# A two-block first group in the first gated layer, and another order of the modulation rows

**Profile.** One profiled execution on the slowest core, in us unless ns is written; L12 is line 12 of the kernel. 1 busy time (PEld: TensorE's weight loads), 2 busy tenths in 40 slices (PEclk: granted clock), 3 DMA queues, 4 the chain that ended last, 5 costly groups with the idle time before them and its releaser, 6 DMA issues.

```text
span 2059.9 us, 25718 instructions
## 1 busy us (share of the span) xinstructions
PE 1948.4 (95%) x9378; PEld 1631.1 (79%) x9378; DVE 1038.9 (50%) x1563; ACT 834.6 (41%) x1276; POOL 838.0 (41%) x414
## 2 busy tenths in 40 slices
PE   4999999999989999888999999999888989999998
PEld 2999999999978875556788888877745767888886
DVE  4879877567456225954313112577985353121123
ACT  4425243334354135652442224437555454232231
POOL 1347565556324321523344454433522324443432
PEclk8999999999999999889999999999989999999999
DMA  8134343443212120003222332332311212232321
GB/s 348 59 126 142 129 160 117 150 148 120 91 62 82 61 71 31 11 1 107 82 92 91 102 106 86 104 113 76 107 63 42 82 42 85 98 112 82 112 82 61
DMA packets 53486, 197.66 MB, mean 96 GB/s; under 512 B 6320, under 2 KB 7056, under 8 KB 51600
## 3 DMA queue, kind: packets, MB, share of 16 engines
q1 hardware_dynamic: 52240, 191.47, 27.4%
q10 hardware_dynamic: 1152, 4.92, 0.7%
HBM read 194.27 MB, written 2.10 MB: 95 GB/s over the span
## 4 chain that ended last, share of the span: by engine, by line
PE 60%; issue 17%; DVE 10%; POOL 6%; ACT 4%; DMA 2%; SPq 0%; POOLq 0%; DVEq 0%; ACTq 0%
PE ps L2271 27%; PE ps L2400 13%; PE ps L2437 8%; POOL wlo L649 6%; PE ps L2285 2%; DMA ada_f<-ada_p 1%; PE ps L2626 1%; PE ps L2258 1%; PE ps L2259 1%; PE ps L2260 1%; PE ps L2698 1%; PE ps L2617 1%; PE ps L2774 1%; DVE ada_prod L1408 1%; PE ps L2799 1%
## 5 line engine op out<-in xcount | busy, mean ns | idle before, releaser
L649 POOL TENSOR_TENSOR wlo<-raw,whi 128x1024 fp32r<-128x1024 f32 x244 | 604.5, 2488 | 997.6 <-ACT whi L702 973.6
L702 ACT ACTIVATE whi<-raw 128x1024 fp32r<-128x1024 f32 x244 | 253.4, 1053 | 289.8 <-PE ps L2271 198.1
L2271 PE MATMUL ps<-h_hi,whi 128*128 128x512 f32 (+2 forms) x992 | 362.2, 379 | 4.3 <-DVE act_a L1565 1.7
L2271 PE MATMUL ps<-h_hi,wlo 128*128 128x512 f32 (+2 forms) x992 | 359.6, 377 | 0.0
L2271 PE MATMUL ps<-h_lo,whi 128*128 128x512 f32 (+2 forms) x992 | 359.0, 376 | 0.0
L2271 PEld LDWEIGHTS ps<-h_hi,whi 128*128 128x128 f32 x992 | 182.7, 188 | 43.0 <-issue 8.1
L656 POOL TENSOR_TENSOR wlo<-raw,whi 128x512 fp32r<-128x512 f32 x108 | 160.3, 1498 | 136.5 <-ACT whi L870 136.1
L2271 PEld LDWEIGHTS ps<-h_lo,whi 128*128 128x128 f32 x992 | 182.3, 188 | 33.4 <-issue 1.0
L2271 PEld LDWEIGHTS ps<-h_hi,wlo 128*128 128x128 f32 x992 | 182.5, 188 | 32.6
L2271 PE MATMUL ps<-g_hi,whi 128*128 128x512 f32 x432 | 168.0, 389 | 0.0
L2271 PE MATMUL ps<-g_lo,whi 128*128 128x512 f32 x432 | 168.0, 389 | 0.0
(11 more groups left out here) (464 smaller groups left out, 3683.0 us busy)
## 6 DMA issues: line engine op xcount, KB each, us to landing
raw<-panels SPq DMA_DIRECT2D x280, 512.0 KB, 3.7
ada_w<-ada_t SPq DMA_DIRECT2D x56, 512.0 KB, 4.1
ada_f<-ada_p SPq DMA_DIRECT2D x8, 1024.0 KB, 19.0
x_lat<-x_t SPq DMA_DIRECT2D x1, 2048.0 KB, 8.1
out<-x_lat SPq DMA_DIRECT2D x8, 256.0 KB, 2.2
x_ctx<-ctx_t SPq DMA_DIRECT2D x1, 1024.0 KB, 10.2
cond_b<-cond SPq DMA_DIRECT2D x1, 1024.0 KB, 21.8
x_ctx<-mem_t ACTq DMA_DIRECT2D x1, 1024.0 KB, 4.8
```

Source lines behind the costliest of these rows:

```text
L649: pool.tensor_tensor(wlo[:, sl], raw[:, sl], whi[:, sl].bitcast(f32), ALU.subtract).then_inc(lo_done, 1)
L702: act.activation(whi[:, sl], raw[:, sl], ACT.Copy).then_inc(hi_done, 1)
L2271: ins = pe.matmul(bank(banks + b, n), wt[:, w], a[:, at_(kc, c0):at_(kc, c0) + n], start=kc == 0 and j == 0, stop=kc == n_k - 1 and j == 2)
```

**Old kernel.**

| what | value |
|---|---|
| time, median of 3 runs | 2064.55 us (2061.88 to 2066.39) |
| profiled execution, its own time | 2061.67 us |
| span of its profile | 2059.9 us |
| TensorE busy (matmul) | 1948.4 us, 95% of the span |
| VectorE busy | 1038.9 us, 50% |
| ScalarE busy | 834.6 us, 41% |
| GpSimd busy | 838.0 us, 41% |
| mean granted TensorE clock | 0.973 of full speed |

**Computes.**

```python
D_MODEL, SEQ, CTX_LEN, D_FF, N_MOD = 1024, 512, 256, 2816, 9

def swiglu(h, w1, w3, w2):
    return (jax.nn.silu(h @ w1) * (h @ w3)) @ w2
...
m_l = jnp.split(cond_lat @ ada_w[i] + ada_b[i], N_MOD, axis=-1)
m_c = jnp.split(cond_ctx @ ada_w[i] + ada_b[i], N_MOD, axis=-1)
x = x + 0.5 * m_l[2][:, None, :] * swiglu(modulate(rms_norm(x, norm1_w[i]), m_l[0], m_l[1]),
                                            ffn1_w1[i], ffn1_w3[i], ffn1_w2[i])
ctx = ctx + 0.5 * m_c[2][:, None, :] * swiglu(modulate(rms_norm(ctx, norm1_w[i]), m_c[0], m_c[1]),
                                                ffn1_w1[i], ffn1_w3[i], ffn1_w2[i])
```

**Modification.** The sizes of the groups go from 4, 4, 4, 4, 2, 4 to 2, 4, 4, 4, 4, 4: two blocks become pair blocks, and the first down stage is half as long, the fifth twice. The eight first modulation rows (16 to 23) are now shared out as four for each plain block in the bookkeeping; in VectorE's list, rows 16, 17, 18 stay around the first two blocks, and the other five follow the second block, ahead of three of the four `token_low`. The later rows are two for each pair block and four for each of the down stages 1 and 2 (before, 1 to 3). SyncE issues three modulation loads, panels 4 to 7, then five modulation loads.

```diff
-L1_SIZES = (4, 4, 4, 4, 2, 4)
+L1_SIZES = (2, 4, 4, 4, 4, 4)
...
-    _c = 2 if _s[0] != "d" else 4 if 1 <= _s[1] <= 3 else 0
+    _c = 4 if _s[0] == "f" else 2 if _s[0] == "m" else 4 if 1 <= _s[1] <= 2 else 0
...
-            for p in range(2 * L1_SIZES[0]):
+            for k in range(3):
+                ada_load(ADA_PE + k)
+            for p in range(L1_DOWN[0] + 4):
                 first_panel(p)
-                for k in {3: (0, 1, 2), 5: (3, 4), 7: (5, 6)}.get(p, ()):
-                    ada_load(ADA_PE + k)
-            first_panel(L1_DOWN[0])
-            first_panel(L1_DOWN[0] + 1)
-            ada_load(ADA_PE + 7)
-            first_panel(L1_DOWN[0] + 2)
-            first_panel(L1_DOWN[0] + 3)
+            for k in range(3, 8):
+                ada_load(ADA_PE + k)
...
                 token_low(0)
                 ada_chunk(a + 2)
                 first_output(1)
-                token_low(1)
-                ada_chunk(a + 3)
-                token_low(2)
-                ada_chunk(a + 4)
-                first_output(2)
-                token_low(3)
-                ada_chunk(a + 5)
-                first_output(3)
-                ada_chunk(a + 6)
-                ada_chunk(a + 7)
+                for k in range(3, 8):
+                    ada_chunk(a + k)
                 dve.wait_ge(ada_used, ada_rows(24))
                 add_bias((2, 3), 2)
                 for r in range(2):
                     link(dve.tensor_scalar(gates[:, r * KC:(r + 1) * KC], mod(r, 2), 0.5, None, ALU.mult))
+                token_low(1)
+                token_low(2)
+                token_low(3)
                 for e in range(2):
```

**Effect.** The kernel now needs 1.0% more time.

| | before | after |
|---|---|---|
| time, median | 2063.72 us (4 runs) | 2086.05 us (4 runs, 2084.09 to 2087.06) |
| ratio to before | | 1.0104 (1.0092 to 1.0116) |
| span of the profile | 2059.9 us | 2085.3 us |
| first plain matmul to first pair-block matmul | 44.53 to 152.54: 108.0 us | 45.78 to 130.64: 84.9 us |
| first plain matmul to ScalarE's root behind the layer | 44.53 to 572.83: 528.3 us | 45.78 to 596.10: 550.3 us |

The kernel is 22.3 us slower by the medians; the ratio puts it at 21.5 us. From there to the end of the layer it lost 22.0 us, so the loss lies in the first gated layer.

The account below looks back on a forecast made before the run. TensorE was taken to bound the first layer. Pair blocks starting at 126.4 instead of 152.2, with 45.7 us moved behind, gave +20 us, plus perhaps 1.5 for slow matmuls: 2086 us forecast, between 2078 and 2092.

Parts of the forecast that it names:

- the sum: First layer: pair-block start 126.4 plus 45.7 us of matmuls moved behind it, less the old start 152.2, gives +20 us.
- The gain of the pair blocks: First layer on TensorE: two plain blocks turned into pair blocks save 24 matmuls, 4.2 us.
- The two waits: TensorE at the first group's end: 11 us for block 1's low part, then 19 us for outputs 0 and 1.
- a list of 25 us of VectorE's work: Chunks, low parts, biases, gates, t4, weight sums and two outputs owed after block 1: 23 us, 25 with GpSimd's slowing.
- The mis-sized term: Slower first matmuls after each TensorE wait, 0.62 us a pair against 0.51 in steady work, add perhaps 1.5 us.
- The other way out: VectorE's chain mostly hidden in its idle time before the third and fourth block; 4.2 us gained, 2061 us; faster 0.04.
- Operations slowed by GpSimd: VectorE's list behind the second block: GpSimd slows it from 23 us to 25.

**Why the prediction was right.**

**The direction and the size were right.** Forecast were 2086 us (2078 to 2092) and 94 in 100 for slower; 2086.05 us was measured, 22.3 us more than before. That the two agree to 0.1 us is luck, since the four executions spread over 3 us and some errors of the sum, told below, cancel; that the sum comes out within 2 us is not. The main cause of the slowdown is that the first group, cut from four plain blocks to two, is too short to cover the work that VectorE has to do before the first residual adds, with the loads and roundings in that chain. TensorE waited 9.9 us for the low part of the second block and 17.6 us for outputs 0 and 1 in the first down stage, where it had waited 3.8 and 0.2 us. These 23.5 us more of waits, and about 3 us more of slow matmuls behind them, less the 4.2 us of matmuls saved and a wait of 0.9 us that is gone from a later group, make 21.6 us; the layer lost 22.0 us in the trace.

**The gain of the pair blocks.** Forecast were 24 matmuls less, 4.2 us. The count of matmuls fell by 24, from 9378 to 9354, and the steady layer kept its pace (537 in 93 us in both traces). The gain is real; the waits with the slow matmuls cost about six times as much. The forecast had left out one more gain: the fifth group, of two blocks before and four now, had a wait of 0.9 us ahead of its down stage, and it is gone.

**The two waits.** The forecast derived 11 and 19 us, from TensorE out of work at 82 us, VectorE's second block done at 93, and a list of 25 us of VectorE's work behind it. The trace has 9.9 and 17.6 us. Less the 1.25 us by which this execution began the layer later, TensorE was out of work at 82.2 and the second block done at 92.1, and the list took 26.1 us. The list was a sum of durations from one trace in another order, and held to about 1 us. The sum went by the end of that list, and rightly so, but the forecast did not say what this means: the two waits are one debt. TensorE may start the third down panel (d = 2) only when VectorE's list ends, so that the first wait has no price of its own. Where the first wait was filled with repeated matmuls down to 1.57 us, d = 2 started 73.95 us after the first plain matmul, against 73.81.

**The mis-sized term** was that of the slow matmuls, "perhaps 1.5" us for both waits. It was priced by the first pair of matmuls behind the 3.8 us wait of before, 0.62 us against 0.51, but the pairs that follow are slower. For the same reason the forecast read "about 2 us" of waiting for outputs 0 and 1 in the kernel before, where the idle time is 0.18 us and the other 1.7 us are slow matmuls; its sum did not rest on that. The rows of before:

```profile
124.40 0.84 PE L2437 MATMUL ps<-g_hi,wlo 128*128 128x384 f32 x2
...
135.80 0.59 PE L2437 MATMUL ps<-g_hi,whi 128*128 128x384 f32 x2 [0.18 <-DVE x_ctx L1573]
```

In the kernel after, the 48 matmuls from d = 2 to the pair block took 11.05 us, where 0.1733 us each gives 8.3: 2.7 us were lost behind the second wait alone, at a granted clock of 0.50. The 2.2 us lost behind the first wait (36 matmuls in 8.5 us instead of 6.2) vanish in the second. The page "TensorE: Matmul & The Clock Gate" of the Trainium skill, section "Why this matters for your kernels", says that idle gaps between bursts of matmuls send the clock back to the lower level. The traces agree: behind idle times of 9.9 and 17.6 us it was 0.50. With both waits partly filled by repeated matmuls it was 0.50 behind 3.10 us and 1.00 behind 1.57 us.

**The other way out did not happen.** It was that VectorE's work would mostly fit into its own idle time, leaving the 4.2 us as a gain and a time of 2061 us. VectorE had no idle time to give: from 93.26 to 119.4 us it did not idle once.

**What the cost is made of.** With the eight modulation rows' products cut to 32 of 1024 columns, the changed kernel took 2075.96 us and the kernel before 2058.74. So the change costs 17.2 us without them and 22.3 with them (17.8 and 21.5 us by each run's ratio to the kernel before, measured beside it); the products are 4 to 5 us of it. With three of the small rows and the three low parts of the token differences moved ahead of the second block's output as well, the kernel took 2070.60 us, 5.4 less, and the second wait was gone: what stands in VectorE's list behind the second block does set that wait. The first wait grew in its place, from 7.8 to 15.7 us. With the new sizes and an order close to the old it took 2087.62 us, so the order of the modulation rows is not the cause. How the remaining 11 to 12 us (2070.60 against 2058.74, or the ratios 1.0028 against 0.9974) divide between the loads' round trips, the token differences and the operations that GpSimd holds up was not isolated.

**Operations slowed by GpSimd** were in the forecast as 2 us and carried about 3: the first product behind the second block took 3.39 us and the last 2.16 instead of 1.23. The page "SBUF — State Buffer" of the Trainium skill, section "Who interferes with whom", says that a VectorE operation with two inputs in SBUF and a GpSimd operation that reads SBUF exclude each other for a whole instruction. The traces agree: where the product was cut to 32 columns, the first took 2.36 us while GpSimd worked, and the next took 0.19 right after.

**What to carry to other kernels.**

The first group of a pipeline, which is cheap to start, also covers what the other engines must prepare. Before it is shortened, add up, in program order, all that the slowest of them still owes by the group's end, and compare it with TensorE's remaining work there. Here a saving of 4.2 us of matmuls was bought with 23.5 us more of waits and about 3 us more of slow matmuls. Two waits in a row that hang on the same list are one debt: price it at the point where the last of them ends. Making one class of that work nearly free gives back less than its busy time, since loads that wait for a ring slot and operations held up by GpSimd take part of its place: ten products of 16 us in all were cut to almost nothing, and outputs 0 and 1 came 7 us sooner.

**What the runs showed of the hardware.**

A VectorE product that met a GpSimd operation waited for it about 2.2 us whatever its own size: 3.39 us against 1.23 alone at 1024 columns, 2.36 against 0.19 alone at 32. Shortening it saved its own 1 us and none of the wait. The token differences of 384 columns likewise took 2.65 us beside GpSimd's work and 0.56 without it. And 3.10 us of idle TensorE were followed by at least 5.5 us at a granted clock of 0.50, the same as behind 17.55 us, while behind 1.57 us it was 1.00.
